# Layer 1's value projections of latent tiles 0 and 1 moved into the prompt mixer of layer 0's expert stage, with that mixer's steps 16 to 128 on a new grid of positions

## The chip, the cores and the metric

One core of a Trainium2 chip runs the whole program. The metric is device time in microseconds (us) per execution; a kernel's time is the median of its runs. The engines of the core are named as in the profile: PE (TensorE, matmuls), PEld (its weight loads), DVE (VectorE), ACT (ScalarE), POOL (GpSimd) and SP (SyncE, which here only issues weight loads). PSUM has eight banks; SBUF tiles go by the program's names.

## The reference, cut to what matters

Two layers are run over 512 latent tokens and 128 prompt ("context") tokens of width 1024, all in float32. Each layer is a mixer of four branches, then an expert layer in which each token reads 128 rows of a table of 16384 experts, chosen by its own scores.

```python
def trunk_layer(x, mod, lp, l, ctx):
    h = modulate(x, lp['norm1_g'], sh1, sc1)
    y, new_ctx = mixer(h, lp, l, ctx)          # z = h @ w_in, then the branches:
    x = x + g1 * y                             # pooling, neighbourhood attention, convolution, differential attention
    h = modulate(x, lp['norm2_g'], sh2, sc2)
    return x + g2 * peer_ffn(h, ...), new_ctx

def peer_ffn chunk(hc):                        # 128 tokens
    ... top-k of products of two key halves gives e (t, 8 heads, 16) and gates g
    act = gelu(einsum('thkd,td->thk', u_tab[e], hc))
    return einsum('thk,thkd->td', g * act, v_tab[e])
```

Two parts of `z = h @ w_in` are the values of the two attentions: `dv` (differential) and `nv` (neighbourhood), each 512 columns wide. They are linear in `h`, so a tile of 128 tokens can be projected as soon as its own `h` is known, whatever the other tiles do.

## The kernel before

**Tiles.** The latent tokens are four tiles of 128 (`NL = 4`), the prompt is a fifth. Activations stand transposed in `x_sb` and `h_sb`, weights come in chunks of 512 KB through a ring of six buffers (`wring`): SP issues each chunk in a fixed order when the buffer's last user is done. A chunk of the value projections serves two of the eight k-slices of all 512 columns.

**Stages.** The prompt's mixer of layer 0 runs first. Then per layer: the front (`L`: convolution gate units `cb`, `ca`, pool units `pl`, then `dv`, `nv`, `dq`, `dk`, `nq`, `nk` for each tile, while DVE runs the 31 taps of the convolution, L1590), the attention jobs, the merge with its gates, the query projections, and the expert stage. In layer 0's expert stage the prompt's mixer of layer 1 runs along, and the last latent tile's new norm ends the stage; then the front of layer 1 starts.

**The expert stage.** A position is one of 512 pairs (tile `t`, index `i`), tile by tile: position 288 is index 32 of tile 2. At each position POOL gathers one expert row per token (128 x 8 KB, 1.05 MB, L702) into one of eight buffers, DVE multiplies it with the token's `h` (L1802), ACT makes the weight (L1111, L1112, L1115), and PE adds the weighted rows into PSUM (L2343, four matmuls, shown as eight instructions). A buffer is free, and the gather eight positions later may be issued, when PE is done with the position. DVE also spreads the next tile's routing over the positions.

**The mixer in it.** `prompt_mixer(1)` is a list of 129 steps, `PSTEPS`, on PE, ACT, DVE and POOL, each engine with its own generator. Step `k` stands behind position `gather_of(k)` on PE, one position later on ACT and three later on DVE:

```python
def gather_of(k):
    return PAIRS + 24 * k // 10                 # PAIRS = 128
step_at = {gather_of(k) for k in range(PSTEPS)}        # PE; + 1 on ACT, + 3 on DVE
```

So all steps stand 2.4 positions apart, from position 128 to 435. Steps 4 to 15 are the convolution and pool units, 16 to 23 the two value projections (`K_DV`, `K_NV`; two 512-column matmuls and a chunk each), 24 to 39 the queries and keys, 12 to 36 carry five convolution taps each on DVE (L1323), 46 to 65 the prompt's attention (four `diff` heads in two steps each, eight `nat` heads in one step each, steps 54 to 61, each with an Exp on ACT between the Gelus of the positions), 66 to 97 the merge (one and a half chunks a step), 98 to 105 the output, 107 the norm, 110 to 126 queries and scores. The order between engines is set by semaphores alone; each engine runs its list in order.

**Norms.** When a tile's experts are summed, its next `h` needs a square (ACT), sums (PE), a root and eight modulations (DVE): `tile_square`, `tile_sums`, `tile_scale`, `tile_mod`. Before, tiles 0 to 2 do this in tile 3 at indices `24 + 32 * t`, tile 3 behind the stage.

**The front of layer 1.** PE runs its units one behind the other through four banks; DVE frees a query or key unit's bank in `qk_norm` (L1610 to L1633) behind the convolution, and PE turns the unit that came two before in `qk_transpose` (L2134). `nv` goes to DRAM (`v_scratch`) and back into windows.

Of the kernel before, what the change touches and what calls it, by code (L numbers as in the profile page):

```python
# [105 lines left out]

def gather_of(k):

    return PAIRS + 24 * k // 10
# [8 lines left out]
def norm_at(t):  # L118

    return 24 + 32 * t  # L120
# [36 lines left out]
def latent_units(l):  # L157
# [5 lines left out]
    for i, b in enumerate(("dv", "nv")):  # L163
        names += [(f"{b}{t}", C_V + 4 * i + 3 if t == NL - 1 else None) for t in range(NL)]
# [23 lines left out]
def prompt_units(l):  # L188
# [5 lines left out]
    names += [("dv", C_V + 3), ("nv", C_V + 7), ("dq", C_QK + 3), ("dk", C_QK + 7), ("tdq", None), ("nq", C_QK + 11),  # L194
# [22 lines left out]
def expert_units(l):  # L217
# [3 lines left out]
    for t in range(NL):  # L221
        if l + 1 < DEPTH and t == NL - 1:
            for n in range(t):
                unit("E", l, f"sum{n}", 4)
        unit("E", l, f"yn{t}", 4)
        if l + 1 < DEPTH and t == NL - 1:
# [66 lines left out]
def backbone(nc, xT, cT, w, ada, small, rowg, lamrow, clay, poolw, subk, rope, edge, mask, bias, ckn, ckd,  # L293
             cvn, cvd, experts, y_prompt, y_sample, o_nk, o_nv, o_dk, o_dv):
    with ExitStack() as cx:
# [6 lines left out]
        vscr = nc.dram_tensor("v_scratch", (LAT, BW), F32, kind="Internal").ap()  # L302

# [46 lines left out]
        tsq, txs, trstd = at(arena, 6144, KD, P), at(arena, 7168, KD, P), at(T, 2560, P)  # L350
# [86 lines left out]
        tile_sq, tile_root = sem("tile_sq"), sem("tile_root")  # L437
# [103 lines left out]
        def _(gp):  # L541
# [43 lines left out]
            def prompt_mixer(l):  # L585
# [25 lines left out]
                yield K_QUERY - 12  # L611
                gp.dma_start(psk, subk[l]).then_inc(p_subk, 16)
# [10 lines left out]
            for l in range(DEPTH):  # L623
# [9 lines left out]
                gp.dma_start(nvc, cvn[l]).then_inc(ctx_in, 16)  # L633
                work = [at(bsb, i * PADDED, PADDED) for i in range(3)]
# [77 lines left out]
        def _(act):  # L712
# [11 lines left out]
            def prompt_mixer(l):  # L724
# [4 lines left out]
                for k in range(PSTEPS):  # L729
# [16 lines left out]
                    if k in (K_DV + 3, K_NV + 3):  # L746
# [6 lines left out]
                        act.dma_start(out[l * P:(l + 1) * P], dst).then_inc(p_state, 16)  # L753
                    for b, name in enumerate(PQK):
# [121 lines left out]
            def tile_square(l, t):  # L876

                if t == 0:
                    act.wait_ge(idx_ready, (l * NL + NL) * 2)
# [3 lines left out]
                act.activation(tsq, x_sb[:, t], ACT.Square).then_inc(tile_sq, 1)  # L883
# [20 lines left out]
            for l in range(DEPTH):  # L904
# [14 lines left out]
                for t in range(NL):  # L919
# [217 lines left out]
                for t in range(NL):  # L1137
                    at_dot = gates_at(t)
                    for i in range(PAIRS):
# [7 lines left out]
                        for n in range(NL - 1 if l + 1 < DEPTH and t == NL - 1 else 0):  # L1147
                            if i == norm_at(n):
                                tile_square(l, n)
                            if i == norm_at(n) + 8:  # L1150
                                tile_sqrt(l, n)
# [12 lines left out]
        def _(v):  # L1164
# [102 lines left out]
            def prompt_mixer(l):  # L1267
# [21 lines left out]
                for k in range(PSTEPS):  # L1289
# [104 lines left out]
                    if K_MERGE <= k < K_OUT:  # L1394
# [9 lines left out]
                        if i:  # L1404
                            own.wait()
                        v.scalar_tensor_tensor(dst, pgt[:, s % 2, :], 1.0, ps[:, 2 + s % 2, 0:P], ALU.add, ALU.mult).then_inc(p_br, 1)
# [79 lines left out]
            def tile_scale(l, t):  # L1486
# [3 lines left out]
                own.link(v.tensor_tensor(txs, x_sb[:, t], trstd.unsqueeze(1).broadcast_to([P, KD, P]), ALU.mult))  # L1490

            def tile_mod(l, t):

                for k in range(KD):
                    op = v.tensor_scalar(h_sb[:, t, k, :], txs[:, k, :], amp[:, l + 1, 0, k, 0:1], mod[:, l + 1, k, 0:1], ALU.mult, ALU.add)
                    if t == NL - 1:
                        op.then_inc(h_ready, 1)
                if t < NL - 1:
                    own.link(op)
# [35 lines left out]
            for l in range(DEPTH):  # L1535
# [293 lines left out]
                for t in range(NL):  # L1829
# [6 lines left out]
                    for i in range(PAIRS):  # L1836
# [20 lines left out]
                        for n in range(NL - 1 if later and t == NL - 1 else 0):  # L1857
                            if i == norm_at(n) + 6:
                                tile_mean(l, n)
                            if i == norm_at(n) + 12:  # L1860
                                tile_scale(l, n)
                            if i == norm_at(n) + 13:
                                tile_mod(l, n)
# [9 lines left out]
        def _(pe):  # L1873
# [53 lines left out]
            def prompt_mixer(l):  # L1927
# [7 lines left out]
                for k in range(PSTEPS):  # L1935
# [10 lines left out]
                    if K_DV <= k < K_QK + 16:  # L1946
                        name = u(("dv", "nv", *PQK)[(k - K_DV) // 4])
# [527 lines left out]
```

## Time and profile before

| | us |
|---|---|
| median of 3 runs | 5020.79 (5018.97 to 5023.07) |
| the profiled execution, its own time | 5019.23 |
| its span, first to last instruction | 5017.4 |
| layer 0's expert stage, first gathered row multiplied to last | 1290.3 to 2757.5 |
| PE units of layer 1's front before attention | 2772.7 to 3046.4 |
| layer 1's expert stage, first row multiplied | 3692.7 |

Busy shares of the whole span are PE 80%, DVE 68%, ACT 33%, POOL 33%, and the chain that ended last is 47% DMA. These are averages over stages with different limits, so the stages are read one by one: the share of the sixteen DMA engines and the GB/s they moved tell whether a stretch of the expert stage is paced by transfers; the gaps ahead of an instruction and their releasers tell who is waited for in the front. DMA reaches 416 to 422 GB/s where it is the limit.

### The profile page before, as it was taken

How to read it: one execution, taken by the hardware profiler on the slowest of the kernel's cores; microseconds unless marked ns; L12 is line 12 of the kernel's file. 1: busy time of each engine (PE TensorE's matmuls, PEld its weight loads, DVE VectorE, ACT ScalarE, POOL GpSimd, SP SyncE). 2: the span in 40 equal slices, each digit the busy share in tenths (PEclk: the TensorE clock that was granted, in tenths of full speed). 3: DMA queues.
4: the chain of work that ended last, by engine and by line, in shares of the span. 5: the costliest groups of instructions: out<-in, count | busy, mean ns of one | idle time of the engine just before them, and what ended most of it. 6: DMA issues, size and time to landing. Idle time of an engine off the chain costs nothing.

```text
span 5017.4 us, 55082 instructions
## 1 busy us (share of the span) xinstructions
PE 4019.8 (80%) x18548; PEld 1868.9 (37%) x18548; DVE 3392.8 (68%) x7296; ACT 1671.9 (33%) x4905; POOL 1640.2 (33%) x1593
## 2 busy tenths in 40 slices
PE   7999899998777776777766998999887866666666
PEld 4774465446433311244321445644553411111111
DVE  4259766777786676765468776777778767576544
ACT  1211643112243435633333045411223433333333
POOL 3004112222343544433343302223234434334432
PEclk8899999998888887798877999999888866766666
DMA  8852537998899999999999252399979999999998
GB/s 305 290 164 93 187 118 287 364 361 328 337 420 420 416 419 418 395 418 418 419 420 392 67 184 76 134 362 367 346 310 420 421 421 421 420 418 418 421 421 355
DMA packets 277146, 1677.79 MB, mean 334 GB/s; under 512 B 31808, under 2 KB 31856, under 8 KB 112384
## 3 DMA queue, kind: packets, MB, share of 16 engines
q0 software_dynamic: 190896, 1365.43, 67.1%
q1 hardware_dynamic: 82944, 302.03, 16.6%
q10 hardware_dynamic: 3024, 6.82, 0.3%
q8 instruction: 148, 2.42, 0.2%
q14 instruction: 134, 1.10, 0.1%
HBM read 1667.33 MB, written 6.82 MB: 334 GB/s over the span
## 4 chain that ended last, share of the span: by engine, by line
DMA 47%; PE 27%; DVE 15%; issue 5%; ACT 5%; POOL 1%; DVEq 0%; SPq 0%; POOLq 0%; ACTq 0%
DMA arena<-experts,bsb 34%; DMA arena<-experts,peidx 11%; PE ps L1910 6%; PE ps L2343 5%; DVE arena L1802 4%; PE ps L2102 4%; DVE arena L1463 2%; PE ps L2185 2%; DVE arena L1590 2%; PE ps L2207 2%; PE ps L2018 1%; DMA wring<-w 1%; ACT T L1115 1%; PE ps L1917 1%; PE ps L2224 1%
## 5 line engine op out<-in xcount | busy, mean ns | idle before, releaser
L2343 PE MATMUL ps<-arena,T 64*64 64x512 f32 x8192 | 1466.7, 808 | 805.9 <-ACT T L1115 803.9
L1802 DVE CUSTOM_DVE_ANT_0 arena<-arena,h_sb 128x1024 f32<-128x1024 f32 x1024 | 1256.5, 1227 | 911.0 <-DMA arena<-experts,bsb 907.9
L702 POOL DMA_INDIRECT arena<-experts,bsb x1024 | 1113.6, 1088 | 1720.8 <-PE ps L2343 1548.8
L2343 PEld LDWEIGHTS ps<-arena,T 64*64 64x64 f32 x8192 | 266.2, 161 | 1839.5 <-ACT T L1115 1742.0
L1111 ACT ACTIVATE bsb<-T 128x1 f32<-128x1 f32 x1024 | 206.9, 202 | 1542.3 <-DVE T L1802 1540.7
L1910 PE MATMUL ps<-h_sb,wring 128*128 128x256 f32 (+2 forms) x2304 | 543.9, 396 | 26.3 <-DVE h_sb L1547 12.3
L1910 PEld LDWEIGHTS ps<-h_sb,wring 128*128 128x128 f32 x2304 | 393.2, 205 | 209.8 <-issue 176.0
L2244 PE MATMUL ps<-h_sb,wring 128*128 128x512 f32 x1024 | 455.3, 598 | 18.4 <-DVE arena L1727 16.2
L685 POOL DMA_INDIRECT arena<-experts,peidx x224 | 237.7, 1061 | 646.3 <-DVE arena L1463 575.9
L1453 DVE CUSTOM_DVE_ANT_0 arena<-arena,h_sb 128x1024 f32<-128x1024 f32 x256 | 313.0, 1223 | 182.8 <-DMA arena<-experts,peidx 181.2
L1115 ACT ACTIVATE T<-pair,bsb 128x64 f32<-128x64 f32 x1024 | 356.0, 348 | 33.6
L2102 PE MATMUL ps<-wring,h_sb 128*128 128x512 f32 x768 | 335.5, 594 | 0.0
L1112 ACT ACTIVATE bsb<-bsb,T 128x1 f32<-128x1 f32 x1024 | 301.5, 294 | 33.3
L2244 PEld LDWEIGHTS ps<-h_sb,wring 128*128 128x128 f32 x1024 | 194.0, 191 | 272.2 <-issue 238.0
L1463 DVE SCALAR_TENSOR_TENSOR arena<-arena,T 128x1024 f32<-128x1024 f32 x224 | 286.9, 1281 | 1.4 <-ACT T L866 1.4
L865 ACT ACTIVATE T<-T 128x1 f32<-128x1 f32 x224 | 45.3, 202 | 597.0 <-DVE T L1453 597.0
L2249 PE MATMUL ps<-arena,wring 128*128 128x512 f32 x512 | 230.2, 592 | 0.0
L2102 PEld LDWEIGHTS ps<-wring,h_sb 128*128 128x128 f32 x768 | 144.7, 191 | 174.0 <-issue 174.0
L1910 PE MATMUL ps<-arena,wring 128*128 128x256 f32 (+1 forms) x768 | 168.0, 380 | 26.7 <-DVEq L1733 25.9
L1590 DVE SCALAR_TENSOR_TENSOR arena<-arena,sm 128x512 f32<-128x512 f32 x240 | 187.8, 860 | 0.3
L1910 PEld LDWEIGHTS ps<-arena,wring 128*128 128x128 f32 x768 | 140.4, 213 | 72.7 <-DVEq L1733 27.6
L2185 PE MATMUL ps<-arena 64*128 64x128 f32 (+2 forms) x512 | 147.6, 423 | 19.0 <-ACT T L1006 16.9
(335 smaller groups left out, 4281.0 us busy)
## 6 DMA issues: line engine op xcount, KB each, us to landing
wring<-w SPq DMA_DIRECT2D x576, 512.0 KB, 6.6
arena<-experts,bsb POOLq DMA_INDIRECT x1024, 16.2
bsb<-bias POOLq DMA_DIRECT2D x16, 512.0 KB, 4.0
arena<-subk POOLq DMA_DIRECT2D x4, 1024.0 KB, 8.4
arena<-experts,peidx POOLq DMA_INDIRECT x256, 8.0
arena<-v_scratch POOLq DMA_DIRECT2D x64, 64.0 KB, 2.1
x_sb<-xT POOLq DMA_DIRECT2D x1, 2048.0 KB, 9.4
v_scratch<-arena ACTq DMA_DIRECT2D x8, 256.0 KB, 2.0
```

Of the source, the lines that this page charges most:

```text
L702: gp.indirect_dma_start(rows[:, n % NS, :], None, experts, bass.IndirectOffsetOnAxis(ap=eidx[:, t % 2, i:i + 1], axis=0)).then_inc(row_in[ ...
L1112: own.link(act.activation(wcol[:, i:i + 1], gel[:, i:i + 1], ACT.Copy, scale=gate[:, t % 2, i:i + 1]))
L1115: act.activation(diag[:, n % ND, :], pair[:], ACT.Copy, scale=wcol[:, i:i + 1]).then_inc(diag_ok, 1)
L1453: v.tensor_tensor_reduce(e, e, htok(NL), 1.0, 0.0, ALU.mult, ALU.add, d).then_inc(p_dot, 1)
L1463: v.scalar_tensor_tensor(yacc0 if i < EARLY else yacc, row, weight_of(i), yacc0 if i <= EARLY else yacc, ALU.mult, ALU.add).then_inc(p_acc, 1)
L1590: op = v.scalar_tensor_tensor(acc[:, c, :], U[:, c, 1 + k:1 + k + LAT], S(col), acc[:, c, :], ALU.mult, ALU.add)
L1802: v.tensor_tensor_reduce(e, e, htok(t), 1.0, 0.0, ALU.mult, ALU.add, dots[:, t % 2, i:i + 1]).then_inc(dot, 1)
L1910: mm = pe.matmul(bank(key, cols), chunk_of(s, l, c)[:, k * P:(k + 1) * P], src(k), start=(k == 0), stop=(k == KD - 1))
L2102: mm = pe.matmul(bank(key), h_sb[:, t, k, :], chunk_of("L", l, c0 + q)[:, kk * 512:(kk + 1) * 512], start=(k == 0), stop=(k == KD - 1))
L2185: mm = pe.matmul(ps[:, b, start % 512:start % 512 + width], q, k, start=True, stop=True, skip_group_check=True)
L2244: mm = pe.matmul(ps[:, s % 2, :], chunk_of("L", l, c)[:, k * P:(k + 1) * P], h_in(k), start=(k == 0), stop=(k == KD - 1))
L2343: mm = pe.matmul(ps[64 * half:64 * half + 64, 6 + g, :], diag[tok, n % ND, :], rows[tok, n % NS, D + half * 512:D + (half + 1) * 512], sta ...
```

## The change

What it does:

- `FRONT_TILES = 2`: in the mixer of layer 1, each of the steps 16 to 23 multiplies its chunk with three sources in place of one: the prompt's `hp`, and `h_sb` of latent tiles 0 and 1. ACT copies the two extra units out and sends them to DRAM: `dv` to a new `d_scratch`, `nv` to `v_scratch`. POOL reads `d_scratch` back into `dv` in layer 1's front.
- The front of layer 1 projects `dv` and `nv` for tiles 2 and 3 only: four units of eight matmuls fewer. The chunks are still loaded for both.
- The norms of tiles 0, 1, 2 move to index 16 of the tile after each, with buffers of their own (`tsq`, `txs`).
- Steps 0 to 15 stay; steps 16 to 128 begin at position 288 and stand 1.33 apart, up to position 436. From 165 to 287 no step stands.
- Waits added: PE ahead of step 16 on the norms of both tiles (`tile_h`); ACT ahead of the second copies on the writes of the first (`dv_out`); POOL ahead of the load of `psk` on `tile_h` and ahead of the read of `d_scratch` on `dv_out`; DVE at the first merge step on `vb_out`.

```diff
+FRONT_TILES = 2
+def front_tiles(l):
+    return range(FRONT_TILES if l else 0)
 def gather_of(k):
-    return PAIRS + 24 * k // 10
+    return PAIRS + 24 * k // 10 if k < K_DV else 2 * PAIRS + 32 + 133 * (k - K_DV) // 100
-def norm_at(t):
-    return 24 + 32 * t
+NORM_AT = 16
...
@@ ACT, prompt_mixer, k in (K_DV + 3, K_NV + 3)
                         act.dma_start(out[l * P:(l + 1) * P], dst).then_inc(p_state, 16)
+                        if l and k == K_NV + 3:
+                            act.wait_ge(dv_out, 16 * FRONT_TILES)
+                        for t in front_tiles(l):
+                            key = u(f"dv{t}" if k == K_DV + 3 else f"nv{t}")
+                            wait_unit(act, key)
+                            act.activation(vfront[:, t, :], bank(key), ACT.Copy).then_inc(free_of(key), 1)
+                            wait_freed(act, key)
+                            pause(act)
+                            (DMA to dscr with dv_out, or to vscr with vb_out[t])
@@ PE, prompt_mixer
+                        if l and k == K_DV:
+                            pe.wait_ge(tile_h, FRONT_TILES)
+                        sources = [(u(base), hp)]
+                        if base in ("dv", "nv"):
+                            sources += [(u(f"{base}{t}"), h_sb[:, t]) for t in front_tiles(l)]
+                        for name, x in sources:
...
+                                mm = pe.matmul(bank(name), x[:, d, :], chunk_of("P", l, c)[:, kk * 512:(kk + 1) * 512], ...)
@@ PE, token_units of the front
-                    for t in range(NL):
+                    first = len(front_tiles(l)) if name in ("dv", "nv") else 0
+                    for t in range(first, NL):
@@ all engines, expert stage
-                        for n in range(NL - 1 if later and t == NL - 1 else 0):
-                            if i == norm_at(n) + 2:
-                                tile_sums(l, n)
+                        if later and t and i == NORM_AT + 2:
+                            tile_sums(l, t - 1)
```

How instructions move, in the program's own order. On PE, in layer 0's expert stage, around the value steps 16 to 19 (L1954 before and L1991 after are the mixer's 512-column matmuls, L2343 and L2381 the expert positions, four matmuls each). Before:

```order
L2343 MATMUL ps<-arena,T 64x512 x8
L1954 MATMUL ps<-wring,h_sb 128x512 x2
L2343 MATMUL ps<-arena,T 64x512 x8
L1954 MATMUL ps<-wring,h_sb 128x512 x2
L2343 MATMUL ps<-arena,T 64x512 x12
L1954 MATMUL ps<-wring,h_sb 128x512 x2
```

After (L1948 is the sums of tile 1's norm):

```order
L1948 MATMUL ps<-arena,ones 128x128 x8
L2381 MATMUL ps<-arena,T 64x512 x56
L1991 MATMUL ps<-wring,h_sb 128x512 x6
L2381 MATMUL ps<-arena,T 64x512 x4
L1991 MATMUL ps<-wring,h_sb 128x512 x6
L2381 MATMUL ps<-arena,T 64x512 x4
L1991 MATMUL ps<-wring,h_sb 128x512 x6
```

Six matmuls stand where two stood, one position apart where two or three stood between.

On ACT, behind step 19, where the `dv` units are copied out (L1112 and L1115, after the change L1140 and L1143, are a position's weight). Before:

```order
L1115 ACTIVATE T<-pair,bsb 128x64
L750 ACTIVATE arena<-ps 128x512
L753 DMA o_dv<-arena 128x512
L1111 ACTIVATE bsb<-T 128x1
L1112 ACTIVATE bsb<-bsb,T 128x1
```

After:

```order
L1143 ACTIVATE T<-pair,bsb 128x64
L766 ACTIVATE arena<-ps 128x512
L769 DMA o_dv<-arena 128x512
L775 ACTIVATE arena<-ps 128x512
L779 DMA d_scratch<-arena 128x512
L775 ACTIVATE arena<-ps 128x512
L779 DMA d_scratch<-arena 128x512
L1139 ACTIVATE bsb<-T 128x1
```

Three copies and three issues stand between two positions' weights, where one of each stood.

On PE, at the start of layer 1's front (L1910 and L1941 the gate and pool units, L2102 and L2140 the token units). Before:

```order
L1910 MATMUL ps<-h_sb,wring 128x512 x96
L2102 MATMUL ps<-wring,h_sb 128x512 x88
L2134 MATMUL ps<-ident,T 128x128 x4
L2102 MATMUL ps<-wring,h_sb 128x512 x8
L2134 MATMUL ps<-ident,T 128x128 x4
```

After:

```order
L1941 MATMUL ps<-h_sb,wring 128x512 x96
L2140 MATMUL ps<-wring,h_sb 128x512 x56
L2172 MATMUL ps<-ident,T 128x128 x4
L2140 MATMUL ps<-wring,h_sb 128x512 x8
L2172 MATMUL ps<-ident,T 128x128 x4
```

Eleven units ahead of the first turn are now seven.

## Rows read from the trace of the kernel before

**Rows 1.** Stretches between two moments (us): busy time of each engine, granted clock, DMA.

```profile
core 0: us, PE busy (x) PEld busy (x) DVE busy (x) ACT busy (x) POOL busy (x), PEclk, DMA share, GB/s
2055.00:2070.00 15.00, 11.67 (x52) 3.98 (x52) 10.10 (x30) 11.39 (x28) 5.25 (x5) 0.66 0.75 292
2070.00:2100.50 30.50, 21.64 (x134) 7.47 (x135) 25.87 (x62) 22.08 (x62) 17.11 (x15) 0.83 0.98 386
```

**Rows 2.** The same view of L1802 alone, two instructions a position.

```profile
1749.80:2100.50 350.70, 153.19 (x248) 0.81 1.00 410
2100.50:2566.40 465.90, 182.65 (x296) 0.87 1.02 418
4038.40:4685.20 646.80, 315.76 (x512) 0.67 1.01 420
```

**Rows 3.** The page's DMA issues: size of each, median us from issue to landing.

```profile
wring<-w SPq DMA_DIRECT2D x576, 512.0 KB, 6.6
arena<-experts,bsb POOLq DMA_INDIRECT x1024, 16.2
v_scratch<-arena ACTq DMA_DIRECT2D x8, 256.0 KB, 2.0
```

**Rows 4.** Chain that ended last (start us, us, what), a gather landed with short queues.

```profile
2087.26 8.38 DMA arena<-experts,bsb
```

**Rows 5.** PE in time order, two value steps, a merge step: start us, us, instruction.

```profile
1765.31 1.98 PE L1954 MATMUL ps<-wring,h_sb 128*128 128x512 f32 x4
1775.36 3.78 PE L1954 MATMUL ps<-wring,h_sb 128*128 128x512 f32 x4
2199.70 2.05 PE L2018 MATMUL ps<-h_sb,wring 128*128 128x128 f32 x16
...
2202.57 1.09 PE L2343 MATMUL ps<-arena,T 64*64 64x512 f32 x8
```

**Rows 6.** ACT in time order, one copy of a value unit and its write.

```profile
2891.42 0.60 ACT L923 ACTIVATE arena<-ps 128x512 f32<-128x512 f32 x1 [6.27 <-PE ps L2102]
2892.09 0.33 ACTq L926 DMA_DIRECT2D v_scratch<-arena  x1
```

**Rows 7.** DVE: five taps of a mixer step, in time order.

```profile
1840.93 1.38 DVE L1323 SCALAR_TENSOR_TENSOR arena<-arena,sm 128x128 f32<-128x128 f32 x5
```

**Rows 8.** DVE in layer 1's tile 2, 32 positions with routing, no mixer: stretch.

```profile
4442.80:4524.20 81.40, 59.37 (x145) 0.66 1.01 416
```

**Rows 9.** ACT in time order, one attention step of the mixer between positions' weights.

```profile
2057.76 1.28 ACT L800 ACT_TABLE_LOAD   x1
2060.14 0.37 ACT L800 ACTIVATE T<-ps,stp 128x128 f32<-128x128 f32 x1 [1.10 <-PE ps L1993]
...
2061.02 0.27 ACT L815 ACTIVATE arena<-ps 64x128 f32<-64x128 f32 x1
2061.31 1.28 ACT L1111 ACT_TABLE_LOAD   x1
2062.61 0.20 ACT L1111 ACTIVATE bsb<-T 128x1 f32<-128x1 f32 x1
...
2063.42 0.19 ACT L1111 ACTIVATE bsb<-T 128x1 f32<-128x1 f32 x1
```

**Rows 10.** PE in time order, layer 1's front.

```profile
2856.88 75.70 PE L2102 MATMUL ps<-wring,h_sb 128*128 128x512 f32 x176
2932.42 0.60 PE L2134 MATMUL ps<-ident,T 128*128 128x128 f32 x4
```

**Rows 11.** DVE in time order there: convolution's end, softening, first `qk_norm`.

```profile
2900.43 2.06 DVE L1590 SCALAR_TENSOR_TENSOR arena<-arena,sm 128x512 f32<-128x512 f32 x3
2914.63 0.22 DVE L1263 TENSOR_REDUCE stp<-pgate 128x4 f32<-128x64 f32 x1 [12.14 <-ACT pgate L855]
...
2927.90 0.20 DVE L1610 RECIPROCAL st<-st 128x8 f32<-128x8 f32 x1 [0.63 <-ACT st L941]
...
2931.25 0.69 DVE L1633 TENSOR_TENSOR T<-T 128x512 f32<-128x512 f32 x1
```

More of the change, by code:

```diff
@@ L163, in latent_units @@
     for i, b in enumerate(("dv", "nv")):
-        names += [(f"{b}{t}", C_V + 4 * i + 3 if t == NL - 1 else None) for t in range(NL)]
+        names += [(f"{b}{t}", C_V + 4 * i + 3 if t == NL - 1 else None) for t in range(len(front_tiles(l)), NL)]
     ends = {f"{b}{NL - 1}": C_QK + 4 * i + 3 for i, b in enumerate(PQK)}
@@ L221, in expert_units @@
     for t in range(NL):
-        if l + 1 < DEPTH and t == NL - 1:
-            for n in range(t):
-                unit("E", l, f"sum{n}", 4)
         unit("E", l, f"yn{t}", 4)
-        if l + 1 < DEPTH and t == NL - 1:
+        if l + 1 < DEPTH:
             unit("E", l, f"sum{t}", 4)
@@ L915, in _ @@
                     act.activation(yT[:, g, :], bank(u(f"pl{g}")), ACT.Copy).then_inc(free_of(u(f"pl{g}")), 1)
-                for t in range(NL):
+                for t in range(len(front_tiles(l)), NL):
                     wait_unit(act, u(f"dv{t}"))
                     act.activation(dv[:, t, :], bank(u(f"dv{t}")), ACT.Copy).then_inc(free_of(u(f"dv{t}")), 1)
-                for t in range(NL):
+                for t in range(len(front_tiles(l)), NL):
                     wait_unit(act, u(f"nv{t}"))
@@ L1146, in _ @@
                             next(mixer)
[L1147 to L1151, printed above, removed]
+                        if l + 1 < DEPTH and t:
+                            if i == NORM_AT:
+                                tile_square(l, t - 1)
+                            if i == NORM_AT + 8:
+                                tile_sqrt(l, t - 1)
                         if l == DEPTH - 1 and t == 1 and i == 30:
@@ L1405, in prompt_mixer @@
                             own.wait()
+                        if s == 0:
+                            for t in front_tiles(l):
+                                v.wait_ge(vb_out[t], 32 * l + 16)
                         v.scalar_tensor_tensor(dst, pgt[:, s % 2, :], 1.0, ps[:, 2 + s % 2, 0:P], ALU.add, ALU.mult).then_inc(p_br, 1)
@@ L1498, in tile_mod @@
                 if t < NL - 1:
-                    own.link(op)
+                    op.then_inc(tile_h, 1)
             def norm_chunk(k):
@@ L2055, in tile_sums @@
                 pe.wait_ge(tile_sq, t + 1)
-                sums(("E", l, f"sum{t}"), P, [tsq[:, k, :] for k in range(KD)])
+                sums(("E", l, f"sum{t}"), P, [tsq[t][:, k, :] for k in range(KD)])
             def first_sums():
@@ L2097, in token_units @@
                         for q in range(4):
-                            if t == 0:
+                            if t == first:
                                 wait_chunk(pe, "L", l, c0 + q)
```

64 lines of the change are left out of this document (40 added, 24 removed).

## The prediction

> **What bounds the kernel now.** I read the stages one by one, since the busy shares of the whole span mix stages with different limits. The table of DMA share by stretch comes first. In layer 0's expert stage the sixteen DMA engines stand at a share of 1.00 to 1.02 and move 410 to 418 GB/s [rows 2], so transfers pace it. With gathers alone a position takes 646.8 / 256 = 2.53 us (512 instructions, two a position) at 420 GB/s [rows 2]; a chunk of 512 KB [rows 3] costs 0.524 MB / 0.42 = 1.25 us more. The one stretch below that is the prompt's attention: 15 us at 292 GB/s and 30.5 us at 386 GB/s [rows 1]. Against 419 that is 15 x (1 - 292/419) + 30.5 x (1 - 386/419) = 4.5 + 2.4 = 6.9 us lost. Second, the queue: a gather lands 16.2 us after its issue (median, [rows 3]), but 8.4 us when little is queued [rows 4]. Eight buffers are in the air, so 16.2 - 8.4 = 7.8 us of lateness by the engines passes before DMA runs dry. Third, the front of layer 1: there PE is the bound, eleven units in one unbroken run of 75.70 us, 6.88 each [rows 10], while DVE's convolution ends at 2900.43 + 2.06 = 2902.5 [rows 11]. So the change moves work from a PE-bound stage into a DMA-bound one, where it is free only as long as the engines keep up within 7.8 us.
>
> All sums are against the profiled execution, 5019.23 us, which is 1.6 us under the median.
>
> **Part by part.**
>
> *A, the front.* Four units of 6.88 [rows 10] go: 27.5 us of PE. The first turn stands behind the first `qk_norm`. PE would reach it at 2932.42 - 27.5 = 2904.9, but DVE leaves the convolution only at 2902.5 and then has the gate's softening (2914.63 to about 2915.9 today, 1.3), the first unit's sums (a 512-wide operation of 0.69 as in [rows 11] and a small one, 0.9), the root on ACT (a table load of 1.28 and an instruction of 0.20 as in [rows 9]), and 2927.90 to 2931.94 = 4.04 of `qk_norm` [rows 11]: 2902.5 + 1.3 + 0.9 + 1.5 + 4.0 = 2910.2. The first turn thus comes 2932.4 - 2910.2 = 22 us earlier, not 27.5: DVE is late next. Behind it units and `qk_norm` alternate at PE's pace as now, and the rest moves along. **-22**; bounds -27.5 (the convolution is nearer than I think) and 0 (rival C).
>
> *B, bytes.* Four writes of 256 KB [rows 3] now lie in a saturated stretch: 1.05 MB / 0.42 = **+2.5**. POOL's read of the scratch back lies in the front, where DMA is idle: 0.
>
> *C.* The 6.9 us that the old attention steps lose go, since those steps move: **-6.9**. E puts their new price.
>
> *D1, steps 16 to 23* (positions 288 to 298, eight steps of 1.33 = 10.64 positions). DMA needs 10.64 x 2.53 + 8 x 1.25 = 36.9 us. PE needs, per step, the old pair of 1.98 [rows 5] (two matmuls, shown as four instructions) and four more 512-column matmuls at 0.86, out of a front unit of eight (6.88 / 8, [rows 10]): 5.4, so 43.2 in eight steps, and 10.64 positions of 1.09 [rows 5], 11.6: 54.8. The ends are modelled and overlap a little, so I take 53.7. ACT puts three copies of 0.60 and three issues of 0.33 [rows 6], 2.8 us, between two positions behind steps 19 and 23; 3.7 with what PE waits on each side. The stretch starts at the lower clock: a pair takes 3.78 in place of 1.98 [rows 5], 2 us. 53.7 + 3.7 + 2 = 59.4, an excess of 59.4 - 36.9 = 22.5. The queue gives 7.8, so **+14.7**. No row shows six such matmuls in a step, so bounds: 8 (the queue gives 16.2, all in the air) and 31 (the lower clock half of the time, queue not full). I take 14.7, nearer the lower bound, because the granted clock in this stage is 0.81 and 0.87 [rows 2], most of the time the higher of its levels (2.4 GHz).
>
> *D2, steps 24 to 39* (queries and keys, with the convolution's taps to step 36). Taps stay five a step: 13 x 1.38 [rows 7] = 17.9. DVE's positions with routing take 59.37 / 32 = 1.86 each [rows 8], 17.3 positions of them 32.2; the units' sums and norms some 7.8. Together 57.9 against DMA's 60.0. Covered by 2 us: **0**, the queue refills a little; bound 6 if DVE also waits.
>
> *E, attention, steps 46 to 65.* A `nat` step runs on ACT from its first table load at 2057.76 to the end of its second at 2062.59, 4.83, of which 1.10 is the wait for PE ahead of the Exp: 3.7 of work [rows 9]. The weights of 1.33 positions are 0.81 each (2062.61 to 2063.42), 1.1; of the wait I take 0.3, since PE's work for the step can be ready earlier when its positions are late anyway: 5.1 a step. DMA gives a step 1.33 x 2.53 = 3.4. Eight steps: 8 x 1.7 = 13.6, and a further 3.5 for the `diff` heads and an extra Sqrt table near by: 17.3 over. About 6 us of queue stand against it. The same arithmetic on the old spacing (3.7 + 1.10 + 2.4 x 0.81 = 6.7 us of ACT against 2.4 x 2.53 = 6.07, over eight steps and with the heads) gives 3.7, where the windows show 6.9 [rows 1], so I add 3: **+14**; bounds 7 (ACT overlaps the wait, full queue) and 27 (1.10 of wait in each step, little queue). If this is right, ACT's table switches set the pace there and DMA waits.
>
> In [rows 9] one can also read what a switch costs: a copy ends at 2061.29, the load runs from 2061.31 to 2062.59, and the weight starts at 2062.61, with no gap. The Trainium skill, "ScalarE: Activation LUTs", section "What ACT_TABLE_LOAD costs", gives 1283 ns for the load and about 1380 ns more for draining the pipeline ahead of it. The load agrees with the row; the drain does not appear in it. By the page's price eight steps with two switches would cost some 22 us more, about 5046; the measurement decides, and the sum keeps 1.28.
>
> *Merge, steps 66 to 97.* a step is 2.87 us on PE (2199.70 to 2202.57, [rows 5]), so PE needs 32 x 2.87 + 42.6 x 1.09 = 138 us under DMA's 42.6 x 2.53 + 48 x 1.25 = 168: 0. The added wait on DVE for `vb_out` is for writes of 2.0 us [rows 3] issued some sixty positions earlier: 0. The wait of PE ahead of step 16 is on norms finished about 40 positions before (index 16 of tile 1's successor, which ends well before position 288): 0. POOL's waits stand between gathers, but on things as old: 0; the gathers queued behind them would pay if not.
>
> *Tail.* The last mixer step stands at position 436 in place of 435, so the last routing behind it moves by about half a position: **+1**.
>
> **Sum:** -22 + 2.5 - 6.9 + 14.7 + 0 + 14 + 1 = +3.3, so 5022.5 for the execution, about **5024** as a median. Two shares of some 25 us cancel, and the sign is open.
>
> **Rivals.**
>
> *A, the queue hides the dense stretch.* If the eight buffers absorb D1 and E down to about today's 6.9 us, the sum is -22 + 2.5 + 1 and at most 6.9 back and forth, -13 to -24: 4997 to 5006, **about 5001**. For it: the old attention lost 6.9 only, and [rows 4] against [rows 3] show a queue worth three positions. Against it: D1's excess of 22 is larger than any queue that eight buffers make. 22%.
>
> *B, slower: engines wait for one another.* A mixer step on DVE stands three positions behind PE and ACT one, and steps now come every 1.33 positions, so PE's next step can need what DVE does behind two or three positions not yet landed. If in the chained steps (46 to 65) PE or ACT waits for the next row's DVE work, each such step costs a position's 2.53 [rows 2]: 19 x 2.53 = 48, of which some 14 is already in E, so **about 5055** (5040 to 5075). It decides when the time from a row's product to PE's end with it exceeds 8 x 2.53 - 8.4 = 11.8 us, since then the buffer comes back too late. Against it: the chain of a step has few turns, and DVE's own positions of 1.86 are under 2.53. 17%.
>
> *C, the front gives nothing.* If the convolution and the pool's gates, not PE, set the first turn, A is near 0: **about 5044**. For it: DVE waits 12.14 us for the gate ahead of the softening [rows 11], and the gate would have to come earlier along with PE. Against it: PE's run is unbroken. 6%.
>
> *D, it does not do what it says* (the moved units are as dear where they are, the mixer's end holds the last route): same, 5%.
>
> **How the numbers follow.** My forecast case has 50%, its own range 5012 to 5036 (D1 8 to 31 and E 7 to 27 are unlikely to be both at one end). A 22%, B 17%, C 6%, D 5%. The range reaches into A and B until two in ten are left out: 5001 to 5048. This kernel can be told from no change by about 0.2%, 10 us. Faster by that: A's 22% and 2 of the forecast case's 50. Within it: 39 of that case's 50 (it ends at 5031) and D's 5. Slower: the remaining 9 of it, B 17%, C 6%.
>
> **What would show it.** Positions 164 to 288 should take 124 x 2.53 = 313 us with no mixer step in them but the norms, in place of 350.7 [rows 2]; positions 288 to 436 take 465.9 today [rows 2], of which the moved steps add some 22 chunks of 1.25, 28 us, and the two losses 29: 523. DMA should fall below 400 GB/s in steps 16 to 23 and again in the attention, the first for PE, the second for ACT. The first turn should come about 22 us earlier after the front's start, with DVE's 12.14 us wait ahead of the softening gone. If the first stretch shows 418 GB/s, D1 was hidden; if ACT's or PE's longest waits in the attention are on DVE's mixer tiles, B is right; if the front's first turn does not move, C. The prediction fails most easily in D1 and E, which no row of before shows at this density.

## The result and the profile after

The changed kernel takes 5028.37 us (median of 12 runs, 5018.33 to 5033.42) against 5017.68 us for the kernel before (12 runs); the ratio is 1.0019, 95% interval 1.0010 to 1.0028. By the ratio it is slower by about 9.5 us, just inside the 0.2% that counts as no change here. (A ratio is estimated from all runs, and is not the quotient of the two medians.) The profiled execution is 5029.28 us, 10.1 above that of before; 5022.5 was forecast for it.

Executions of either kernel differ by some 15 us, and the part ahead of layer 0's first position, whose code no variant below changes, took between 1277.5 and 1290.8 us in their profiles. So totals are read from medians and ratios with their intervals, and a cause is read inside its own stretch. One execution of the last version below took 12168.99 us in a slow state: it counts in that version's median (5003.28 without it) and not in its ratio.

The first view is of L1833 in the changed kernel (L1802 before), two instructions a position, in the stretches that answer to the first two of [rows 2]:

```profile
1742.60:2057.70 315.10, 153.53 (x248) 0.67 1.01 420
2057.70:2586.60 528.90, 180.13 (x296) 0.89 0.98 390
```

Positions 164 to 288 take 315.1 us (350.7 before), DMA at 420 GB/s; the 148 positions behind them take 528.9 us (465.9 before) at 390. From the start of position 164 to the start of position 436 it is 845.9 us in place of 816.9, 29.0 more: the views end 2.0 us and 0.3 us ahead of the latter start. The next view cuts the second stretch into the value block (steps 16 to 23), the steps up to the attention, the attention with the first merge steps, and the rest. Columns are as in [rows 1]:

```profile
core 0: us, PE busy (x) PEld busy (x) DVE busy (x) ACT busy (x) POOL busy (x), PEclk, DMA share, GB/s
2057.70:2119.10 61.40, 58.26 (x197) 21.31 (x194) 45.94 (x120) 11.59 (x39) 16.45 (x13) 0.95 0.85 300
2119.10:2228.40 109.30, 79.85 (x389) 26.76 (x391) 81.43 (x240) 63.65 (x159) 40.72 (x35) 0.87 1.02 416
2228.40:2305.70 77.30, 58.35 (x309) 22.22 (x301) 55.41 (x136) 61.74 (x148) 25.75 (x24) 0.72 0.88 331
2305.70:2586.60 280.90, 236.34 (x1804) 159.47 (x1800) 121.38 (x261) 82.62 (x285) 89.22 (x80) 0.93 1.02 416
```

I call a stretch's length times (1 - GB/s / 420) its loss. The value block loses 61.4 x (1 - 300/420) = 17.5 us, with PE busy 58.3 of its 61.4 us. The attention loses 77.3 x (1 - 331/420) = 16.4. The other two lose about 1 and 2.7. The kernel before loses 7.1 in its attention, positions 256 to 288:

```profile
2018.10:2100.60 82.50, 60.15 (x335) 19.73 (x328) 65.35 (x187) 61.38 (x158) 37.28 (x33) 0.73 0.95 384
```

PE in the value block, in time order (answers to [rows 5]):

```profile
2060.97 5.42 PE L1991 MATMUL ps<-wring,h_sb 128*128 128x512 f32 x12
2066.32 1.09 PE L2381 MATMUL ps<-arena,T 64*64 64x512 f32 x8
...
2085.42 1.09 PE L2381 MATMUL ps<-arena,T 64*64 64x512 f32 x8
2089.65 1.09 PE L2381 MATMUL ps<-arena,T 64*64 64x512 f32 x8 [3.14 <-ACT T L1143]
2090.67 7.11 PE L1991 MATMUL ps<-wring,h_sb 128*128 128x512 f32 x12
```

Step follows position without a gap. Behind step 19 PE waits 3.14 us for a weight, and the next step then takes 7.11 us, not 5.42; the granted clock in its first half is 0.51, about the lower level (1.2 GHz), after 1.00 ahead of the wait:

```profile
2090.70:2094.20 3.50, 3.50 (x9) 1.43 (x6) 1.96 (x2) 2.33 (x10) 1.21 (x1) 0.51 1.01 389
```

ACT shows why the weight is late: it had waited for the value unit, with the weights of six landed positions queued behind that wait, and then made three copies and three issues first:

```profile
2085.53 0.60 ACT L766 ACTIVATE arena<-ps 128x512 f32<-128x512 f32 x1 [15.45 <-PE ps L1991]
...
2088.68 0.20 ACT L1139 ACTIVATE bsb<-T 128x1 f32<-128x1 f32 x1 [0.45 <-ACT arena L775]
```

ACT in the attention (answers to [rows 9]) runs almost without idle time in the `nat` steps:

```profile
2254.36 1.28 ACT L828 ACT_TABLE_LOAD   x1
2255.65 0.37 ACT L828 ACTIVATE T<-ps,stp 128x128 f32<-128x128 f32 x1
...
2256.22 0.28 ACT L836 ACTIVATE T<-ps 128x128 f32<-128x128 f32 x1
2256.52 1.28 ACT L1139 ACT_TABLE_LOAD   x1
2257.81 0.20 ACT L1139 ACTIVATE bsb<-T 128x1 f32<-128x1 f32 x1
...
2266.98 0.37 ACT L828 ACTIVATE T<-ps,stp 128x128 f32<-128x128 f32 x1 [1.10 <-PE ps L2030]
```

The wait of 1.10 ahead of the Exp in [rows 9] is gone in the first of these steps and comes back in three later ones, 2.5 us together. PE in turn waits for ACT's weights (window 2225:2305; us in total, times, longest us), and for hardly anything else:

```profile
PE ps L2381 <- ACT T L1143: 21.1, 10, 3.2
```

Of positions 328 to 360, 99.8 us, 27 table loads for Exp (L828) and for the weights (L1139) take 34.6 us, the two costliest groups of ACT's work there (line, operation, count, busy us, mean ns, idle us before them):

```profile
L1139 ACT ACT_TABLE_LOAD x15 | 19.2, 1283 | 0.3
L828 ACT ACT_TABLE_LOAD x12 | 15.4, 1283 | 0.2
```

In layer 1's front (answers to [rows 10, 11]), first DVE's convolution and first `qk_norm`, then PE:

```profile
2919.55 6.70 DVE L1621 SCALAR_TENSOR_TENSOR arena<-arena,sm 128x512 f32<-128x512 f32 x10
2926.40 0.22 DVE L1291 TENSOR_REDUCE stp<-pgate 128x4 f32<-128x64 f32 x1
...
2932.52 0.69 DVE L1664 TENSOR_TENSOR T<-T 128x512 f32<-128x512 f32 x1
```

```profile
2933.27 0.66 PE L2172 MATMUL ps<-ident,T 128*128 128x128 f32 x4 [4.40 <-DVE T L1664]
2933.77 8.73 PE L2140 MATMUL ps<-wring,h_sb 128*128 128x512 f32 x16
2942.34 0.60 PE L2172 MATMUL ps<-ident,T 128*128 128x128 f32 x4
2942.77 7.03 PE L2140 MATMUL ps<-wring,h_sb 128*128 128x512 f32 x16
```

PE stands idle 4.40 us for DVE ahead of the first turn; DVE comes straight from the convolution, without its 12.14 us of [rows 11]. The unit behind the gap takes 8.73 us, the next 7.03. The granted clock tells why: 0.60 in the first half of that unit, most of it at the lower level, and 1.00 after it.

```profile
2933.70:2938.00 4.30, 4.30 (x9) 1.81 (x7) 4.13 (x12) 2.38 (x4) 0.00 (x0) 0.60 0.64 267
2938.00:2942.40 4.40, 4.40 (x12) 1.92 (x11) 2.87 (x5) 0.00 (x0) 0.72 (x1) 1.00 0.74 206
```

### The profile page after: what moved, and what is told of

Same layout as the page of the kernel before. It is cut to its first block, busy times and chain, and to the rows that moved or that the text cites. A ratio compares the mean times of both kernels' runs of the same rounds, so it can differ in the third digit from the quotient of the medians.

```text
span 5027.3 us, 55089 instructions
## 1 busy us (share of the span) xinstructions
PE 4038.4 (80%) x18548; PEld 1843.6 (37%) x18548; DVE 3386.4 (67%) x7296; ACT 1667.1 (33%) x4905; POOL 1624.7 (32%) x1594
## 4 chain that ended last, share of the span: by engine, by line
DMA 45%; PE 27%; DVE 17%; issue 5%; ACT 5%; POOL 1%; SPq 0%; DVEq 0%; ACTq 0%; POOLq 0%
DMA arena<-experts,bsb 31%; DMA arena<-experts,peidx 11%; PE ps L2381 6%; PE ps L1941 6%; DVE arena L1833 4%; DVE arena L1621 3%; DMA wring<-w 3%; PE ps L2140 2%; PE ps L2223 2%; PE ps L2245 2%; DVE arena L1494 2%; PE ps L1991 2%; PE ps L2055 2%; PE ps L2060 1%; PE ps L2262 1%
## 5 line engine op out<-in xcount | busy, mean ns | idle before, releaser
L2381 PE MATMUL ps<-arena,T 64*64 64x512 f32 x8192 | 1516.5, 832 | 768.2 <-ACT T L1143 757.8
L1833 DVE CUSTOM_DVE_ANT_0 arena<-arena,h_sb 128x1024 f32<-128x1024 f32 x1024 | 1253.8, 1226 | 813.1 <-DMA arena<-experts,bsb 802.7
L718 POOL DMA_INDIRECT arena<-experts,bsb x1024 | 1089.9, 1064 | 1768.8 <-PE ps L2381 1601.1
L2381 PEld LDWEIGHTS ps<-arena,T 64*64 64x64 f32 x8192 | 269.7, 164 | 1859.0 <-ACT T L1143 1743.9
L1139 ACT ACTIVATE bsb<-T 128x1 f32<-128x1 f32 x1024 | 206.3, 201 | 1423.6 <-DVE T L1833 1403.8
L1941 PE MATMUL ps<-h_sb,wring 128*128 128x256 f32 (+2 forms) x2304 | 540.8, 394 | 28.8 <-DVE h_sb L1578 12.5
L1941 PEld LDWEIGHTS ps<-h_sb,wring 128*128 128x128 f32 x2304 | 389.9, 203 | 209.1 <-issue 172.1
L1143 ACT ACTIVATE T<-pair,bsb 128x64 f32<-128x64 f32 x1024 | 355.9, 348 | 39.1 <-PE ps L2381 5.7
L1140 ACT ACTIVATE bsb<-bsb,T 128x1 f32<-128x1 f32 x1024 | 301.5, 294 | 33.3
L2140 PE MATMUL ps<-wring,h_sb 128*128 128x512 f32 x704 | 309.9, 597 | 0.0
L2140 PEld LDWEIGHTS ps<-wring,h_sb 128*128 128x128 f32 x704 | 133.3, 192 | 159.8 <-issue 159.8
L1941 PE MATMUL ps<-arena,wring 128*128 128x256 f32 (+1 forms) x768 | 157.9, 363 | 25.1 <-DVEq L1764 24.3
L1941 PEld LDWEIGHTS ps<-arena,wring 128*128 128x128 f32 x768 | 132.4, 200 | 64.6 <-DVEq L1764 26.0
```

The costliest lines, as they stand in the source:

```text
L718: gp.indirect_dma_start(rows[:, n % NS, :], None, experts, bass.IndirectOffsetOnAxis(ap=eidx[:, t % 2, i:i + 1], axis=0)).then_inc(row_in[ ...
L1140: own.link(act.activation(wcol[:, i:i + 1], gel[:, i:i + 1], ACT.Copy, scale=gate[:, t % 2, i:i + 1]))
L1143: act.activation(diag[:, n % ND, :], pair[:], ACT.Copy, scale=wcol[:, i:i + 1]).then_inc(diag_ok, 1)
L1833: v.tensor_tensor_reduce(e, e, htok(t), 1.0, 0.0, ALU.mult, ALU.add, dots[:, t % 2, i:i + 1]).then_inc(dot, 1)
L1941: mm = pe.matmul(bank(key, cols), chunk_of(s, l, c)[:, k * P:(k + 1) * P], src(k), start=(k == 0), stop=(k == KD - 1))
L2140: mm = pe.matmul(bank(key), h_sb[:, t, k, :], chunk_of("L", l, c0 + q)[:, kk * 512:(kk + 1) * 512], start=(k == 0), stop=(k == KD - 1))
```

## Experiments

Theory: the front gives some 22 us; the value block takes its loss from PE's matmuls and the attention from ACT's table loads at the denser spacing. Rivals: copies, writes or waits make the value block's loss; chained waits between DVE and the others make the attention's; moved work costs as much as it saves wherever it stands. Each ratio is against runs of the kernel before that were taken alongside; their medians are 5018.97 (grid alone, a quarter of the columns, no table loads, one tile on the old grid), 5018.92 (the three with steps apart, fewer taps) and 5017.17 (the last two).

**The grid alone.** No extra units, the front as before:

```diff
-FRONT_TILES = 2
+FRONT_TILES = 0
... (the waits on the extra units go with them)
```

> The new grid and the earlier norms alone, no extra units in steps 16 to 23, layer 1's front as before. My theory (the value block is lost to PE's extra matmuls, the attention block to the spacing): the value block loses nothing, since eight steps of two matmuls and 10.6 positions need about 27 us of PE where DMA needs 37; the attention block keeps the loss of the changed kernel, about 17 us of DMA time around positions 336 to 368, in place of the 8 us that the old spacing loses; the front as before. About 9 us slower than before, so 5027. Rival (the attention block only loses because the value block left the queue empty ahead of it): within 2 us of before.

5032.83 us, ratio 1.0030 (1.0019 to 1.0042): 14 us slower than before, where 9 was expected. Value block, then positions 328 to 360:

```profile
2057.30:2111.40 54.10, 45.87 (x184) 12.98 (x184) 46.19 (x120) 15.17 (x52) 19.11 (x17) 0.88 1.02 416
2190.90:2291.70 100.80, 71.12 (x379) 26.90 (x378) 74.96 (x188) 81.18 (x190) 35.30 (x32) 0.73 0.87 328
```

The value block loses 0.5 us, the attention 22.1, more than in the changed kernel. So the value block's loss comes with the extra units, and the grid by itself costs the attention 15 us over before. The rival that the attention loses because the value block left the queue empty is refuted with the opposite sign.

**A quarter of the columns.** The changed kernel, with the extra matmuls cut:

```diff
+w = 512 if x is hp or base not in ("dv", "nv") else 128
-mm = pe.matmul(bank(name), x[:, d, :], chunk_of("P", l, c)[:, kk * 512:(kk + 1) * 512], ...)
+mm = pe.matmul(bank(name)[:, 0:w], x[:, d, :], chunk_of("P", l, c)[:, kk * 512:kk * 512 + w], ...)
```

> The changed kernel, but the four extra matmuls of each value step multiply 128 columns in place of 512 (left out: three quarters of the values of tiles 0 and 1); copies, writes, waits and the grid stay. My theory (PE's time for these matmuls is what DMA waits for in the value block): a step shrinks from 5.4 to about 3.2 us, eight steps and their positions from 62 to about 38 + 3 for ACT's copies, against DMA's 37; the loss there falls from 17 to about 4 us: about 13 us faster than the changed kernel, 5015. Rival (the copies and writes on ACT between two positions' weights, or the waits): the loss stays, 5026 to 5028.

5014.92 us, ratio 0.9989 (0.9978 to 1.0000). Value block and attention:

```profile
2061.90:2117.40 55.50, 50.96 (x255) 21.51 (x252) 46.30 (x120) 18.77 (x58) 19.90 (x18) 0.95 1.02 419
2198.20:2298.80 100.60, 70.54 (x379) 26.58 (x377) 74.97 (x190) 81.08 (x190) 36.62 (x32) 0.74 0.88 327
```

With the same copies, writes and waits, the same wait of 3.14 us behind step 19 among them, the value block loses 0.1 us. So what it loses in the changed kernel is PE's time for the matmuls. The attention loses 22.3, as with the grid alone. The two losses are not additive: ahead of the attention, at position 324, a gather lies 21.1 us ahead of its product in the changed kernel and 17.8 with the grid alone (start times of L718 and L1833), so the attention begins with more in flight. That this is what saves the 6 us is argued, not shown.

**No table loads.** The changed kernel, with Exp replaced in the prompt's attention of layer 1:

```diff
-act.activation(pprob[...], bank(...), ACT.Exp, ...)
+act.activation(pprob[...], bank(...), (ACT.Square if l else ACT.Exp), ...)
```

> The changed kernel with the Exp of the prompt's attention in layer 1 replaced by a Square, which needs no table load behind a Gelu (left out: the right probabilities of that attention). My theory (ACT's table loads pace the attention block): up to twelve pairs of loads of 1.28 us go, ACT's step falls from about 5 to 2.5 us against DMA's 3.4, and the loss around positions 336 to 368 falls from 17 to about 5 us (the root of the heads and the first merge step stay chained): about 12 us faster than the changed kernel, 5016. Rival (DVE's chained waits for PE and ACT in steps 1.33 positions apart make the loss): under 4 us faster.

5012.25 us, ratio 0.9988 (0.9975 to 1.0000). Value block and positions 328 to 360:

```profile
2056.60:2118.10 61.50, 58.23 (x198) 21.30 (x195) 45.97 (x120) 11.75 (x39) 14.38 (x13) 0.96 0.84 305
2204.10:2290.20 86.10, 63.17 (x376) 24.33 (x375) 74.34 (x188) 50.95 (x167) 37.40 (x31) 0.82 0.99 402
```

The value block is as in the changed kernel. Positions 328 to 360 hold 8 table loads in place of 31. The attention takes 86.1 us in place of 99.8 and loses 3.7 in place of 16.4, at the same spacing and with the same chain of DVE, PE and ACT. So the table loads make most of the loss, 12.7 of 16.4 us; chained waits have 3.7 us at most.

**Value steps apart, attention apart, both.** The changed kernel with other positions only (first step, its position, hundredths of a position between steps; the loop that reads `GRID` is left out here):

```diff
-return PAIRS + 24 * k // 10 if k < K_DV else 2 * PAIRS + 32 + 133 * (k - K_DV) // 100
+GRID = ((0, 128, 240), (16, 288, 240), (24, 307, 123))                    # value steps apart
+GRID = ((0, 128, 240), (16, 288, 100), (46, 319, 240), (66, 367, 111))    # attention apart
+GRID = ((0, 128, 240), (16, 288, 240), (24, 307, 100), (46, 330, 210), (66, 372, 104))  # both
```

> The changed kernel with steps 16 to 23 put 2.4 positions apart (288 to 304), the rest 1.23 apart up to position 434. My theory: at 2.4 positions a step needs 5.4 + 2.6 = 8.0 us of PE against DMA's 7.3, 5.6 us over in eight steps, which the queue of eight buffers hides; the value block's loss falls from 17 to about 3 us, the attention's rises by some 3: about 11 us faster than the changed kernel, 5017. Rival (the block loses by what it holds, not by how dense it stands): the same as the changed kernel.

> The changed kernel with the attention's steps 46 to 65 put 2.4 positions apart, steps 16 to 45 at 1.0 and 66 to 128 at 1.11. My theory: the attention's loss falls from 17 to about 6 us, as at the old spacing; the value block, now 1.0 apart, needs 8 x (5.4 + 1.1) = 52 of PE against 8 x 3.8 = 30 of DMA and loses about as much as before, 15 to 20: about 9 us faster than the changed kernel, 5019. Rival (the merge's steps 1.11 apart become a new loss): no faster than the changed kernel.

> The changed kernel with the value steps 2.4 apart, the attention's 2.1 apart and all other steps about 1.0 apart (128 at 436). My theory: both losses shrink, 17 to about 3 and 17 to about 8, and the merge at 1.04 positions has DMA 4.5 us a step against PE's 2.87 + 1.13 = 4.0, so no new loss: about 22 us faster than the changed kernel, 5006, and faster than before. Rival (steps 1.0 apart make new losses in the projections and the output): 5020 to 5030.

Their medians are 5013.23 (0.9991, 0.9981 to 1.0001), 5008.25 (0.9980, 0.9969 to 0.9991) and 5011.97 (0.9990, 0.9977 to 1.0003), where 5017, 5019 and 5006 were expected. Value block and attention of the first two, in this order:

```profile
2065.10:2170.80 105.70, 96.59 (x397) 33.06 (x394) 85.53 (x240) 39.54 (x115) 37.60 (x32) 0.96 0.99 391
2199.70:2330.00 130.30, 95.93 (x546) 43.59 (x550) 89.74 (x220) 90.72 (x226) 45.34 (x38) 0.74 0.90 362
```

```profile
2056.60:2128.80 72.20, 70.71 (x248) 25.08 (x248) 51.97 (x140) 19.75 (x59) 20.52 (x16) 0.99 0.91 338
2181.50:2305.00 123.50, 80.89 (x458) 24.59 (x462) 96.78 (x236) 90.51 (x238) 56.12 (x48) 0.79 1.00 407
```

Value steps 2.4 apart lose 7.3 us instead of 17.5, more than the 3 forecast; the attention, denser, loses 18.0. Attention steps 2.4 apart lose 3.8, and the value block at 1.0 loses 14.1, less than at 1.33. On PE its eight steps take 50.0 us with 7 positions between them, without the wait behind step 19 and the slow step after it; at 1.33 they take 56.8 with 9. In the version with both, the two lose 7.4 and 11.5:

```profile
2056.30:2163.10 106.80, 100.47 (x408) 34.65 (x404) 86.59 (x244) 39.55 (x115) 36.46 (x32) 0.96 0.99 391
2190.90:2324.80 133.90, 96.16 (x500) 32.06 (x500) 94.75 (x222) 95.85 (x243) 58.59 (x48) 0.71 0.96 384
```

So each loss shrank when its own steps were put farther apart, as the theory has it. But the value block at 1.0 shows that spacing is not all of it, the gains don't add up, and the version with both apart did not reach its 5006.

**Fewer taps.** The changed kernel, with 8 of layer 1's convolution instructions left out:

```diff
-for k in range(CONV_W):
+for k in range(CONV_W - 4 if l and pair[0] else CONV_W):
```

> The changed kernel without the last four taps of the second pair of channels in layer 1's convolution (left out: those taps), eight instructions of 0.69 us on DVE, 5.5 us. My theory (in the front DVE is the next bound behind PE, by the 4.4 us that PE stands idle ahead of the first turn): the first turn comes 4.4 us earlier and the unit behind it no longer runs at the lower clock, 1.7 us: about 6 us faster than the changed kernel, 5022. Rival (the first turn waits for something that does not end with the convolution): the same as the changed kernel.

5021.33 us, ratio 1.0007 (0.9994 to 1.0021), where 5022 was expected. From PE's start in the front to the first turn 133.0 us (137.6 in the changed kernel, 159.7 before), with no gap ahead of it, and no slow unit behind it:

```profile
2924.47 1.88 PE L2140 MATMUL ps<-wring,h_sb 128*128 128x512 f32 x4
2926.19 0.60 PE L2172 MATMUL ps<-ident,T 128*128 128x128 f32 x4
2926.62 7.03 PE L2140 MATMUL ps<-wring,h_sb 128*128 128x512 f32 x16
```

So in the changed kernel DVE's convolution sets the first turn, as step A had it.

**One tile on the old grid.**

```diff
-FRONT_TILES = 2
+FRONT_TILES = 1
-    return PAIRS + 24 * k // 10 if k < K_DV else 2 * PAIRS + 32 + 133 * (k - K_DV) // 100
+    return PAIRS + 24 * k // 10
```

> Only tile 0's values are taken along (FRONT_TILES = 1), all steps on the old grid of 2.4 positions from 128 on, the norms at index 16 of the next tile. My theory: at 2.4 positions a value step with four matmuls needs 1.98 + 2 x 0.86 + 2.4 x 1.09 = 6.3 us of PE, less than DMA's 2.4 x 2.53 + 1.25 = 7.3, so nothing is lost there; the old attention spacing keeps its 8 us; two writes of 256 KB fewer than with two tiles, +1.2; the front loses two units, -13.75, and the convolution is not yet the bound. About 12 us faster than before, 5005. Rival (work taken into the saturated stage costs there what it gives in the front): no difference from before, 5018.

5010.51 us, ratio 0.9989 (0.9976 to 1.0001), 5 us behind the forecast. The first turn came 146.3 us after the front's start, 13.4 earlier than before, as forecast; and the value steps, positions 160 to 192, lose under 1 us. But positions 164 to 288 took 7.0 us longer: the attention loses 12.2 us, not 7.1, where the norm of tile 1 now falls into it. Its square of 1.04 us stands on ACT between two table loads, and positions 256 to 288 read:

```profile
2055.12 1.04 ACT L911 ACTIVATE arena<-x_sb 128x1024 f32<-128x1024 f32 x1
...
2057.22 1.28 ACT L828 ACT_TABLE_LOAD   x1
```

```profile
2006.00:2094.60 88.60, 63.17 (x340) 21.25 (x336) 69.80 (x198) 64.30 (x161) 37.13 (x32) 0.73 0.93 362
```

**The same with later norms.**

```diff
-NORM_AT = 16
+NORM_AT = {1: 16, 2: 32, 3: 32}
... (read as NORM_AT[t])
```

> The one-tile version on the old grid, with the norms of tiles 1 and 2 at index 32 in place of 16 (tile 0's stays at 16, steps 16 to 23 need it). In the one-tile version the stage came out 7.0 us longer between positions 164 and 288 than before, where 1.2 was expected; the norm of tile 1 stood at positions 272 to 285, in the middle of the attention's last steps. Theory (the norm's square on ACT and its products on DVE there are what the block loses on top): the loss between 256 and 288 falls from 12.3 to about 7.2 us of DMA time, the time between 164 and 288 to about 352.5: 5 us faster than the one-tile version, 5005. Rival (the writes of tile 0's values or the value steps cost it): the stretch stays at 358.

```profile
2016.90:2099.80 82.90, 60.49 (x343) 19.96 (x336) 65.45 (x187) 61.40 (x158) 38.62 (x34) 0.75 0.97 383
```

The loss is 7.3 us again and positions 164 to 288 take 352.2 us, 1.4 over before. So it was the norm; which of its parts, the square on ACT or the products on DVE, is not shown. 5008.48 us, ratio 0.9970 (0.9956 to 0.9984), where 5005 was expected.

**One tile, attention wider.** Against the changed kernel:

```diff
-FRONT_TILES = 2
+FRONT_TILES = 1
-    return PAIRS + 24 * k // 10 if k < K_DV else 2 * PAIRS + 32 + 133 * (k - K_DV) // 100
+GRID = ((0, 128, 230), (46, 234, 320), (66, 298, 219))
-NORM_AT = 16
+NORM_AT = {1: 16, 2: 56, 3: 56}
... (the loop that reads GRID; NORM_AT read as NORM_AT[t])
```

> The one-tile version with the attention's steps 46 to 65 put 3.2 positions apart (234 to 294), the steps ahead of it 2.3 and those behind it 2.2 apart, and the norms of tiles 1 and 2 at index 56, past the attention. Theory: at 3.2 positions DMA gives a step 8.1 us, ACT needs 3.7 + 3.2 x 0.81 = 6.3 and some wait, so the 8 us that the old spacing loses fall to about 1; the merge at 2.2 stays under DMA. With 13.4 of the front and 1.2 for the writes: about 20 us faster than before, 4998. Rival (the loss is bound to the chained steps, whatever their spacing): as the version before it, 5005.

Positions 240 to 304, the attention and what follows:

```profile
1966.10:2129.60 163.50, 115.15 (x665) 37.45 (x658) 123.06 (x314) 98.46 (x276) 73.95 (x66) 0.77 1.00 411
```

It loses 3.5 us, where 1 was expected and 7 stood before. 5004.47 us (4998 expected), ratio 0.9963 (0.9947 to 0.9978): the lowest of all, faster than both kernels, but its interval overlaps that of the version before it. The rival that moved work costs as much as it saves wherever it stands is refuted by these last two and by the version with the attention apart.

## Why the forecast came out

The sum was +3.3; measured were +10.1 in the profiled execution and about +9.5 in the ratio, inside the forecast case's own range of 5012 to 5036. That range reaches from faster to slower, so the total tests little; the steps test more:

- **A, the front.** The first turn came 22.1 us earlier (159.7 to 137.6 us after the front's start), for the reason given: DVE is late next. Missing was what a gap costs behind it: from first to last turn 115.7 us in place of 114.0, the unit at the lower clock. Of the rest of the front, 646.3 us before and 652.3 after, the 6.0 us can't be told from what such stretches differ by: it is 650.7 with the grid alone, where the front is that of before, and 644.0 to 655.1 over all variants. So between the last position of layer 0 and the first of layer 1 the two profiles show 13.2 us gained, not 22. Part of that is scatter: this stretch took 936.5 and 941.9 us in the two profiles with the front of before (the second is the grid alone), and 917.0 to 925.7 in the six with the front of the changed kernel, 921.5 in the mean, so 17.7 less.
- **C, the old idle stretch.** Positions 164 to 288 at 315.1 against 313 forecast: right.
- **D1, value block.** 17.5 us lost, 14.7 forecast. PE took from 2060.97 to 2117.74 for the eight steps and the 9 positions between them, 56.8 us, the gap behind step 19 and the slow step after it included. The forecast's 59.4 counts 10.64 positions; with 9 it is 59.4 - 1.64 x 1.09 = 57.6. The same 9 positions and 8 chunks cost DMA 9 x 2.53 + 8 x 1.25 = 32.8, so the excess is 24.0, and my estimate of what the queue took up is 24.0 - 17.5 = 6.5, where the forecast gave it 7.8. Counted alike it is 22.3 - 14.1 = 8.2 with the value steps 1.0 apart, 12.2 - 7.3 = 4.9 with them 2.4 apart (62.7 us on PE, 16 positions) and 3.6 - 0.1 = 3.5 with a quarter of the columns (36.4 us, 9 positions): the term has the right size, but it is not one number. That also shows why 2.4 apart lost more than its 3: the 5.6 over that it counted on left out ACT's gap and the slow step.
- **D2.** No loss between the blocks (416 GB/s): right.
- **E, attention.** 16.4 lost, 14 forecast. The mechanism, ACT's loads, is shown by the run without them. The size is luck in part. The forecast's terms give 13.6 + 3.5 = 17.1, not 17.3, and the 3.7 for the old spacing, on which its +3 rests, does not come out of them: 8 x (6.7 - 6.07) is 5.0 ahead of any heads. And 17.3 + 3 without any queue is near what the grid alone loses, 22.1; the 5.7 less are seen only behind a value block that has lost 17.5.
- **Merge and tail.** 416 GB/s, and 186.9 us in place of 187.0 for the last 74 positions: the +1 of the tail did not appear.
- **B, bytes.** +2.5 is too little to be seen by itself.

By stages the profiled executions differ by -6.7 us ahead of layer 0's first position (the same code, so scatter), +28.5 in layer 0's expert stage (25.3 forecast, from B, C, D1, E and the tail), -13.2 from there to layer 1's first position (-22 forecast) and +1.3 behind it. With the front's mean gain of 17.7 in place of 13.2 and without the scatter ahead, the parts give 28.5 - 17.7 + 1.3 = 12.1, near the medians' 10.7. The forecast was right in kind in each stage; it was 3 us short in the stage, and in the front too hopeful by 9 in this profile and by some 4 in the mean, of which 1.7 are explained.

Rival A (the queue hides it) fell at 300 GB/s in the value block; its own sum, -18.5 with 6.9 either way, is -11.6 to -25.4, not -13 to -24. Rival B (waits on one another) named a real sign: from a row's product to PE's end with it, its 11.8 us were passed, with up to 34.0 us in the value block and 15.8 in the attention (starts of L1833, ends of L2381). But in the value block PE was busy, not waiting, but for 3.14 us; and in the attention PE's waits were on ACT's weights and not on DVE's mixer tiles, and taking the loads away at the same spacing took most of the loss. Rival C fell with the first turn. The rule on table loads of the Trainium skill, "ScalarE: Activation LUTs", section "What ACT_TABLE_LOAD costs", would have added a further 1.38 us to each load. This trace does not agree: in the rows above the load at 2256.52 starts 0.02 us behind the copy ahead of it and takes 1.28, and the weight starts 0.01 us behind the load.

What stays open: why the version with both blocks apart lost 11.5 us in an attention at 2.1 positions, where 2.4 lost 3.8 (9.0 of the 11.5 lie in positions 360 to 368, 29.2 us at 290 GB/s, where PE's granted clock was 0.56; at 2.4 no eight positions of the attention lost much over 2.5, at clocks of 0.75 and more; whether the clock is cause or result is not shown), and whether a fuller queue is what lowers the attention's loss behind the value block.

## What to carry to other kernels

Work moved from an engine's stage into a transfer-bound one is free only while each engine's time for the block stays under the transfers' time for the same positions, give or take what the buffers in flight hold (here some 3.5 to 8 us by estimate); compute it for the densest block, not for the stage, and count the same positions on both sides. A moved step brings its neighbours along: here the grid that was compressed for the new work, not the work, cost the attention 15 us. Taking along half as much, at a spacing that the engines can hold, was worth more than all of it on the grid of the change; the best version with all of it, the attention apart, stands at 0.9980, and its interval overlaps those of the half (0.9970 and 0.9963).

## What the runs showed of the hardware

A unit that followed 4.40 us of idle PE ran at a granted clock of 0.60 for its first 4.3 us and took 8.73 us in place of 7.03; in the value block, behind 3.14 us of idle, the clock was 0.51 for 3.5 us and a 5.42 us step took 7.11. So in these two places a short gap cost some 1.7 us more than its own length. A switch of ACT's table took 1.28 us, with 0.01 to 0.02 us on either side of it; a Square between Gelus needed none. Identical code ahead of layer 0's first position took 1277.5 to 1290.8 us from one profiled execution to the next.
